# Earlier first weights and a reordered first tile in a two-layer gated decoder trunk

### What does this kernel compute?

```python
def rmsnorm(x, g):
    return x * rsqrt(mean(x * x, -1) + EPS) * g
def even_layer(h, ...):                      # layer 0
    xa, gb, gc, za, xp, zp = split(h @ w_in)
    ya = gb * conv3(gc * xa) * silu(za)      # 512 channels
    yb = multiscale_pool(xp, ...) * silu(zp) # windows 2, 4, 8, 16, then a linear map per group
    return concat([ya, yb]) @ w_out
def odd_layer(h, ...):                       # layer 1
    u, v, z = split(h @ w_in)
    sv = tril(w_s) @ layernorm(v) + b_s      # over chunks of 128 positions, per head
    return (u * sv * silu(z)) @ w_out
# x is (4, 8192, 1024) float32; twice:
x = x + rmsnorm(mixer(rmsnorm(x, pre_norm)), post_norm)
```

### What does the change do?

Four things change. The load of the first weights (`w0` 0) is issued before any other work of GpSimd in ORDER, and `w0` 3 right after `w0` 1. Row 1 is scaled (`pre` 0,1) before row 2 is squared. On TensorE the first half group moves from before row 3's transposes to before row 2's, and the 4 warming matmuls before row 1's transposes are dropped. The next tile's first rows wait for `w0` 6 instead of `w0` 7, and the reciprocal of the pooling counts moves from `pre` 0,0 to `pre` 0,3.

```diff
@@ _order
     st = [("ldp", 0, 0), ("ldp", 0, 1), ("ldp", 0, 2), ("ldp", 0, 3), ("ldp", -1, 0),
-          ("sq", 0, 0), ("var", 0, 0), ("w0", 0, 0), ("sq", 0, 1), ("var", 0, 1), ("w0", 0, 1), ("pre", 0, 0), ("sq", 0, 2), ("var", 0, 2),
-          ("pre", 0, 1), ("tr", 0, 0), ("sq", 0, 3), ("var", 0, 3), ("tr", 0, 1), ("pre", 0, 2),
-          ("pre", 0, 3), ("tr", 0, 2), ("tr", 0, 3), ("w0", 0, 3), ("w0", 0, 4),
+          ("w0", 0, 0), ("sq", 0, 0), ("var", 0, 0), ("sq", 0, 1), ("var", 0, 1), ("w0", 0, 1), ("w0", 0, 3), ("pre", 0, 0), ("pre", 0, 1),
+          ("sq", 0, 2), ("var", 0, 2), ("tr", 0, 0), ("sq", 0, 3), ("var", 0, 3), ("tr", 0, 1), ("pre", 0, 2),
+          ("pre", 0, 3), ("tr", 0, 2), ("tr", 0, 3), ("w0", 0, 4),
@@ sync
                     if s == ("ldp", 1, 0):
-                        e.wait_ge(s_w0[7], 16)
+                        e.wait_ge(s_w0[6], 16)
@@ tensor
                     if k == 0:
-                        warm((14, 4, 4, 0)[j])
-                    if k == 0 and j == 3:
+                        warm((14, 0, 4, 0)[j])
+                    if k == 0 and j == 2:
                         first_half(0)
@@ vector, pre
-                    if s == ("pre", 0, 0):
-                        e.wait_ge(s_cst, 16)
+                    if s == ("pre", 0, 3):
                         e.wait_ge(s_zero, 1)
                         e.reciprocal(out=small[:, 282:346], in_=cst[:, 48:112]).then_inc(s_rcnt, 1)
@@ vector, tr
                     e.wait_ge(p_tr, nTr[s])
+                    if s == ("tr", 0, 0):
+                        e.wait_ge(s_cst, 16)
```

### What did one profiled run look like?

One profiled execution on the slowest core, in us unless ns is written; L12 is line 12 of the kernel. 1 busy time (PEld: TensorE's weight loads), 2 busy tenths in 40 slices (PEclk: granted clock), 3 DMA queues, 4 the chain that ended last, 5 costly groups with the idle time before them and its releaser, 6 DMA issues.

```text
span 938.2 us, 16037 instructions; the slowest of 8 cores (936.7 to 938.2 us)
## 1 busy us (share of the span) xinstructions
PE 918.3 (98%) x4579; PEld 436.4 (47%) x4670; DVE 588.3 (63%) x992; ACT 426.5 (45%) x1103; POOL 430.5 (46%) x376
## 2 busy tenths in 40 slices
PE   7999999999999999999999999999999999999997
PEld 4554444444444444444444444444444444444443
DVE  3575787968778786886845455463545644555435
ACT  4263554363463535445264354544545355353312
POOL 6333435553443454435546463543535535355342
PEclk9999999999999999999999999999999999999999
DMA  8998353395244143425969434144243333431142
GB/s 174 184 199 226 112 147 129 100 166 180 68 154 116 69 135 112 158 68 120 228 157 191 137 113 135 70 134 112 97 129 111 119 86 119 108 136 45 57 147 112
DMA packets 61878, 120.98 MB, mean 129 GB/s; under 512 B 6608, under 2 KB 35536, under 8 KB 61792
## 3 DMA queue, kind: packets, MB, share of 16 engines
q1 hardware_dynamic: 52880, 103.04, 35.9%
q0 software_dynamic: 8912, 16.91, 12.2%
HBM read 103.28 MB, written 33.55 MB: 146 GB/s over the span
## 4 chain that ended last, share of the span: by engine, by line
PE 93%; DVE 2%; issue 2%; DMA 1%; ACT 1%; POOL 0%; DVEq 0%; POOLq 0%; ACTq 0%
PE psG L444 56%; PE psO L588 21%; PE psG L545 12%; PE psG L558 2%; PE psG L588 1%; DMA Win<-win 1%; DVE tmpw L799 1%; ACT xs L624 1%; DMA ring<-x 1%; POOL small L956 0%; PE psG L522 0%; DVE hT L733 0%; ACT tmpo L699 0%; PE psG L567 0%; PE psG L488 0%
## 5 line engine op out<-in xcount | busy, mean ns | idle before, releaser
L444 PE MATMUL psG<-hT,Win 128*128 128x512 bf16 (+1 forms) x2533 | 564.9, 376 | 4.4 <-DMA Win<-win 0.9
L444 PEld LDWEIGHTS psG<-hT,Win 128*128 128x128 bf16 x2592 | 250.6, 98 | 284.9 <-issue 3.8
L992 POOL TENSOR_TENSOR ring<-ring,tmpo 128x1024 f32<-128x1024 f32 x60 | 147.9, 2465 | 83.7 <-DVE tmpo L921 83.6
L699 ACT ACTIVATE tmpo<-psO 128x1024 f32<-128x1024 f32 x60 | 61.3, 1021 | 123.1 <-PE psO L588 123.0
L588 PE MATMUL psO<-Wout,yT 128*128 128x512 bf16 x504 | 115.1, 379 | 0.4
L986 POOL TENSOR_TENSOR small<-small 128x1 f32<-128x1 f32 x64 | 42.8, 668 | 156.9 <-DVE small L897 154.0
L545 PE MATMUL psG<-Wv,hT 128*128 128x512 bf16 x504 | 112.5, 379 | 0.6 <-DVE tmpa L852 0.2
L624 ACT ACTIVATE xs<-ring,small 128x256 bf16<-128x256 f32 x224 | 93.5, 498 | 26.1 <-POOL small L956 26.1
L588 PE MATMUL psO<-Win,yT 128*128 128x512 bf16 x450 | 103.8, 379 | 0.7
L672 ACT ACTIVATE vbuf<-psG,small 128x512 bf16<-128x512 f32 x64 | 46.3, 773 | 119.3 <-DVE small L837 119.3
L981 POOL TENSOR_TENSOR yT<-tmpa,tmps 128x512 bf16<-128x512 f32 x64 | 80.6, 1270 | 32.8 <-DVE tmps L843 32.4
(11 more groups left out here) (87 smaller groups left out, 780.7 us busy)
## 6 DMA issues: line engine op xcount, KB each, us to landing
ring<-x SPq DMA_DIRECT2D x72, 512.0 KB, 5.9
ring<-x SPq DMA_DIRECT2D x224, 128.0 KB, 3.9
x<-ring SPq DMA_DIRECT2D x32, 512.0 KB, 3.1
out<-ring SPq DMA_DIRECT2D x31, 512.0 KB, 2.8
Win<-win POOLq DMA_DIRECT2D x8, 512.0 KB, 14.0
Win<-winz POOLq DMA_DIRECT2D x8, 512.0 KB, 14.5
Wout<-wout POOLq DMA_DIRECT2D x4, 512.0 KB, 24.3
Wv<-winv POOLq DMA_DIRECT2D x4, 512.0 KB, 16.0
```

The source lines that it names most:

```text
L444: i = e.matmul(out=dst, lhsT=Win[:, slot, dk, :], rhs=rhs[:, dk, :], start=(dk == 0), stop=(dk == 7))
L699: e.activation(out=tmpo[nOut[s] % 2][:, :], in_=pso(k, j), func=AF.Square, scale=RD, accum_out=c_pss(k, j)).then_inc(a_po, 1)
L992: e.tensor_tensor(out=x_in[:, :], in0=x_in[:, :], in1=tmpo[n % 2][:, :], op=ALU.add).then_inc(g_add, 1)
```

### What were the times without the change?

| what | before |
|---|---|
| median of 3 runs | 940.74 us (939.75 to 941.66) |
| the profiled execution's own time | 939.73 us |
| span of its slowest core | 938.2 us (the cores: 936.7 to 938.2) |
| TensorE matmul busy | 918.3 us, 98% |
| VectorE, ScalarE, GpSimd busy | 588.3, 426.5, 430.5 us |
| TensorE's share of the chain that ended last | 93% |
| mean granted clock of the cores | 0.996 to 0.999 |

### What was predicted before the run?

TensorE, busy for 98% of the span, was taken to bound the kernel. From 940.7 us, a 1.2 us lead came off and 0.8 us was added back as lost later: 940.3 us, range 938.5 to 942.3.

### What happened to the run time?

About level: a run takes 0.18% more time than it did.

| | before | after |
|---|---|---|
| median time | 940.15 us | 942.12 us |
| ratio, 95% interval | | 1.0018 [1.0011, 1.0024] |
| profiled execution | 939.73 us | 941.67 us |
| span of its slowest core | 938.2 us | 940.1 us |
| mean granted clock of the cores | 0.996 to 0.999 | 0.993 to 0.998 |

The change costs 0.18%, about 1.7 us, and the interval lies above 1, so the loss is clear of noise.

What follows compares the result with a forecast made beforehand.

Steps and rivals of the forecast that it cites:

- a gain of 0.4 us: Whole kernel: what the forecast kept of about 1.2 us of lead, as only idle DMA time filled at the start counts.
- Weights requested some 5 us earlier remove that wait.: Start, ahead of the first half group: the earlier request removes TensorE's 0.90 us of waiting for weights.
- Less about 0.5 us for sharing and for the lower clock.: Start: 0.5 us off the 1.5 to 2 us lead, for rows sharing DMA with 1 MB of weights and fewer warming matmuls.
- 1.2 us earlier: Start: lead left when the second pair of chunks follows, 19.60 us before the change on the core read.
- 0.6 us of lead from moving row 2's transposes behind the group: Start, TensorE: moving these transposes behind the first half group takes about 0.6 us out of its way.
- All weights and the next tile's rows still pass the same full engines in nearly the same order.: DMA engines, after the start: given as a reason why most of the 1.2 us lead does not survive.
- a lead is given back near 59 us: Row 3 of tile 1, awaited 0.97 us, TensorE losing 1.08 us: an earlier TensorE waits longer there; 0.8 us given back in the sum.
- only what TensorE gains before its unbroken stretch of matmuls can reach the end: Whole kernel: TensorE is busy for 98% of the span, so nearly all such gains, and nothing else, reach the end.
- The strongest way to the other side: Start and tile 1: early weights delay rows, lower clock, start 2 us later, late rows add; 942.9 us; slower had chance 0.13.
- Row 1's scaling ahead of row 2's square: Start, ScalarE: scaled first, row 1 could begin its scaling near 10.3 us instead of 11.52.

### Why was the prediction wrong, and what it had right?

A few words for what follows: the first half group is the first 16 matmuls on real data, the second pair is the next two of the first tile's four chunks, filler is the `warm` matmuls on zeros, a gate is the wait of a load for an earlier weight piece (`w0` 6 or 7), and the long group is the 64 matmuls in a row that begin near 63 us, behind the next tile's transposes. Means are over the eight cores of one profiled execution.

**The cause.** The change cost 0.18% (940.15 to 942.12 us, ratio 1.0018) through two losses in the first 80 us, and either alone keeps the time up. One is missing work of TensorE ahead of the first half group: it waits 2.29 us there in the mean for weights, its clock falls or, having fallen already, does not come back in time, and the group took 2.9 to 3.6 us instead of 1.91 on five of eight cores. The other is the gate of the next tile's first rows, moved from weight piece 7 to piece 6. With the gate put back alone the kernel took 941.71 us, with 16 instead of 4 filler matmuls ahead of the first group alone 941.78 us, with both 940.21 us, ratio 0.9999 [0.9990, 1.0009] to the kernel before. The gate moved alone in the kernel before took 941.81 us, ratio 1.0022.

**The time.** The forecast was 940.3 us from a base of 940.7 (the median of 3 runs; it is 940.15 of 22), no change worth speaking of, within 938.5 to 942.3. The measured 942.12 lies near the upper end, and the sign was wrong: the forecast kept a gain of 0.4 us where there is a loss of 1.7. That the time still fell inside the range is the width of the range, not the reasoning.

**"Weights requested some 5 us earlier remove that wait."** This step failed first. In the mean of the cores the request went out at 2.69 instead of 7.66 us, but the first half group began at 15.35 us, after 15.47 before, and all eight cores now wait for weights there, 2.29 us in the mean (0.26 before, five of them none). The DMA engines were full, so the early request took its time from the input rows: row 3's square moved from 11.84 to 14.44 us, and came back to 12.03 when the requests alone were taken back. The Trainium skill, page "DMA: Bandwidth & Descriptors", section "Queues, rings and completion order", says that each DMA engine takes turns between the queues it has work for. By that rule the rows, which SyncE issues, and the weights, which GpSimd issues on another queue, slow each other, and the trace agrees: with both queues at work at once, row 2 is squared 1.0 us and row 3 2.6 us later in the mean, and the weights arrive at most 0.1 us earlier in the mean (at 15.35 us, and by 15.47 before).

**"Less about 0.5 us for sharing and for the lower clock."** The mechanism was named and mis-sized. The first 16 matmuls took 2.9 to 3.6 us instead of 1.91 on five of eight cores (0.86 us more in the mean of all), on three of them the transposes behind slowed too, and the second pair started 1.07 us later in the mean (20.19 after 19.12), where the forecast had it 1.2 us earlier. Between row 1's transposes and the weights TensorE has 4 filler matmuls and then 1.4 to 3.2 us of waiting; with 16 filler matmuls there the group took 1.91 us on all eight cores. The sum also counted 0.6 us of lead from moving row 2's transposes behind the group. That is real for the start of the group and not for the second pair, which now has 16 transposes ahead of it instead of 8 (1.06 instead of 0.61 us at the full clock). The Trainium skill, page "TensorE: Matmul & The Clock Gate", section "What's actually happening", says that a gate holds an idle array at half its clock and that activity releases it; the traces agree (on core 0 1.00, then 0.50 from 16 us on behind the wait of 3.15 us, 1.00 again by 20 us).

**"All weights and the next tile's rows still pass the same full engines in nearly the same order."** The order did change, by one number in the diff that the sum did not price. The first two rows of tile 1 were released at 34.13 instead of 37.86 us in the mean. Nobody needs them so early (the first of them is squared at 46 us), and they take the engines from the weights: piece 9, for which rows 2 and 3 wait, landed 1.0 us later, and row 3's square moved from 58.47 to 59.58 us. With the gate moved alone in the kernel before, piece 9 landed 1.7 us later and row 3's square moved to 59.53. SyncE's own waits, core 7, before:

```profile
SPq L357 <- DMA Win<-win: 33.2, 1, 33.2
SPq L359 <- DMA Win<-win: 6.6, 1, 6.6
```

and after:

```profile
SPq L357 <- DMA Win<-win: 30.6, 1, 30.6
SPq L359 <- DMA Win<-win: 11.7, 1, 11.7
```

The first wait is shorter by 2.6 us, the second longer by 5.1. In the eight kernels piece 9 was there by 46.5 to 46.9 us where rows wait for piece 7, and by 48.0 to 48.8 where they wait for piece 6 (48.72 with the early request alone, whose DMA engines ran dry).

**Half right: a lead is given back near 59 us.** The forecast said that a TensorE that comes early waits longer for row 3 of tile 1. It does. After the change the core with the earliest second pair (18.46) waited 2.37 us between 25 and 70 us, and the one with the latest (22.33) 0.88. Only this was used to shrink a gain, while a wait there also has a price of its own: on one core the clock fell again and the 64 matmuls took 15.12 instead of 13.97 us.

**One core was read where eight count.** The forecast held that only what TensorE gains before its unbroken stretch of matmuls can reach the end, and that was right. But the sum used the slowest core of one trace. In the profiled executions of all eight kernels (before, after and the six experiments) the reported time was 861.2 to 861.5 us more than the end of the long group on the latest core: 78.49 and 939.73 us before, 80.22 and 941.67 after. So the time is that of the core which is last at 80 us. After the change two cores are last there, for different reasons. Core 7 started its second pair at 22.33 us and its long group 43.92 us behind that, with only 0.88 us of waiting between 25 and 70 us: its loss is all from the start. Core 6 started its second pair early, at 19.01, and its long group 46.07 us behind, and that group took 15.12 instead of 13.97 us: its loss is all from the late rows. Losses that hit different cores do not add, since either of the two leaves some core late. That fits with what the runs gave: taking back one alone changed little (ratios 1.0014 and 1.0016, whose intervals hold 1.0018), and the gate alone (1.0022) and the early request alone (1.0024) each cost as much as the whole change.

**The strongest way to the other side was the real one.** It had the rows delayed by the early weights, the half groups at the lower clock and the late rows of tile 1, at 942.9 us. The start did come later, by 1.07 us in the mean and by 2.2 us on the latest core. It was given a chance of 0.13, as slower by over 0.2%.

**Open.** With the early requests taken back and the new order and the moved gate kept the kernel took 942.48 us, and the second pair started at 20.02 us; with the early request alone in the kernel before it was 942.48 us too, and 20.98. So each of the two is enough to spoil the start, and their shares in the changed kernel are not split; the second of these runs also had a hole of its own in the DMA engines' work. Nor was the filler that the change drops behind row 0's transposes put back alone: the clock fell near 9 to 12 us on 29 of 40 cores in the five kernels without it, and on 10 of 24 in the three with it, one execution each. Whether the new order gains with the old requests, the old gate and enough filler was not tried either. Row 1's scaling ahead of row 2's square came out as forecast (9.86 us on core 6) and was worth nothing, because the group then waits for the weights. The moved reciprocal is still there in the kernel with both put back, so it costs nothing that the runs resolve.

### What carries over to other kernels?

Where the DMA engines are full, as here, an earlier request trades one landing for another: list what lands later (here row 3, by 2.6 us) before counting the gain, and read a moved gate on a load as a change of the transfer order even if it is one digit in the diff. Before matmuls are pulled ahead of other work, ask what keeps TensorE busy until their operands land. On eight cores read the stage's end on each of them: a small change pays only if the latest core moves.

### What did the runs show of the hardware?

The fall of the clock does not follow the idle time alone, and a slow group need not be the work of the wait right ahead of it. In the changed kernel core 1 idled 1.46 us ahead of row 0's transposes and its clock fell at 10 to 11 us; in the kernel before core 1 idled 3.51 us there and kept 1.00. With the gate put back, core 1 waited 2.01 us for weights and ran the first group in 1.91 us, core 2 waited 1.71 us and took 3.57; both clocks had fallen between 9 and 10 us, and only that of core 1 was back at 1.00 when the group began. Of the 16 slow first groups of the changed kernel, of the one with the gate put back and of the one with the requests taken back, 9 were of this second kind, at 0.50 since before the wait for weights. In the kernel before, the 4 filler matmuls behind row 0's transposes took 1.03 us on six cores and 1.91 us on two. Waits of 1.8 to 2.3 us in all between 60 and 67 us came, in the eight kernels, on six cores with 15.1 to 15.7 us instead of 13.97 for the 64 matmuls behind them, while 2.06 us of waiting on core 1 of the changed kernel did not.

Not expected either was how tight the rest is: 861.2 to 861.5 us from the end of the long group on the latest core to the reported time, over eight kernels.
